# The first modulation chunk joined with the first projection, and a fourth chunk of latent tiles moved ahead of the context tiles

**Profile.** The page is one execution under the profiler, slowest core; times in us unless marked ns, Lnnn a source line. Parts: engine busy times, 40 slices in busy tenths (PEclk is TensorE's granted clock), DMA queues, the critical chain, the costliest instruction groups (busy, mean ns, idle before and its releaser), DMA issues. The chain is left out here.

```text
span 2945.4 us, 50832 instructions
## 1 busy us (share of the span) xinstructions
PE 2604.3 (88%) x11125; PEld 1613.2 (55%) x11126; DVE 1661.6 (56%) x3040; ACT 1308.0 (44%) x2072; POOL 506.6 (17%) x664
## 2 busy tenths in 40 slices
PE   4997999869999999999939798989699999999980
PEld 1443545436666666666614345644466666666650
DVE  1424653647666765656648306935566757665656
ACT  1114652126655654555513104632356656664541
POOL 0000000112222222222200000000122222222222
PEclk9998999989999999999969899999799999999995
DMA  7474001159978977876776301011588888887767
GB/s 279 185 313 135 1 27 58 72 196 351 341 272 304 339 276 273 290 282 239 281 291 214 122 0 61 1 49 72 221 299 331 328 291 326 330 320 268 276 235 294
DMA packets 143455, 651.13 MB, mean 221 GB/s; under 512 B 33556, under 2 KB 40724, under 8 KB 85140
## 3 DMA queue, kind: packets, MB, share of 16 engines
q1 hardware_dynamic: 80156, 423.94, 38.7%
q10 hardware_dynamic: 19704, 139.58, 13.3%
q0 software_dynamic: 43520, 86.68, 8.0%
HBM read 630.04 MB, written 91.32 MB: 245 GB/s over the span
## 5 line engine op out<-in xcount | busy, mean ns | idle before, releaser
L1925 PE MATMUL e_psH<-e_w13h,e_xh 128*128 x1184 | 592.9, 501 | 52.5 <-DVE e_w13l L2108 23.7
L2108 DVE TENSOR_TENSOR e_w13l<-ring,e_w13h x512 | 592.6, 1219 | 41.0 <-ACT e_w13h L2013 37.3
L1951 PE MATMUL e_psY<-ring,e_gt 128*128 x1184 | 564.4, 604 | 5.4 <-ACT e_gt L2026 5.4
L2013 ACT CAST e_w13h<-ring x512 | 497.8, 1042 | 83.2 <-issue 58.2
L1925 PE MATMUL e_psH<-e_w13l,e_xh 128*128 x1184 | 473.3, 400 | 0.0
L2121 DVE TENSOR_TENSOR e_xl<-e_psT,e_xh 128x512 fp32r<-128x512 f32 x296 | 197.8, 688 | 417.8 <-ACT e_xh L2033 269.5
L1911 PE MATMUL e_psT<-ident,e_xg 128*128 128x128 f32 x1184 | 323.2, 275 | 10.2 <-DMA e_xg<-h_rows,e_gidx 6.7
L1925 PEld LDWEIGHTS e_psH<-e_w13h,e_xh 128*128 128x128 f32 x1184 | 227.6, 192 | 169.1 <-issue 131.6
L1931 PE MATMUL e_psH<-e_w13h,e_xl 128*128 x1184 | 307.9, 402 | 0.0
L1951 PEld LDWEIGHTS e_psY<-ring,e_gt 128*128 128x128 f32 x1184 | 213.1, 190 | 162.4 <-issue 150.1
L2033 ACT CAST e_xh<-e_psT 128x512 fp32r<-128x512 f32 x296 | 169.5, 587 | 276.3 <-PE e_psT L1911 149.4
(11 more groups left out here) (295 smaller groups left out, 2872.4 us busy)
## 6 DMA issues: line engine op xcount, KB each, us to landing
ring<-in_exp_w SPq DMA_DIRECT2D x256, 1024.0 KB, 8.3
ring<-in_exp_w ACTq DMA_DIRECT2D x130, 1024.0 KB
p_lead<-in_ada_w SPq DMA_DIRECT2D x40, 1024.0 KB, 6.4
v<-y_rows SPq DMA_DIRECT2D x54, 512.0 KB, 5.3
f_Y<-y_rows SPq DMA_DIRECT2D x12, 1536.0 KB, 16.5
ring<-in_c_w_in SPq DMA_DIRECT2D x6, 2048.0 KB, 9.8
ring<-in_ada_w SPq DMA_DIRECT2D x8, 1024.0 KB, 16.5
ring<-in_sh_w SPq DMA_DIRECT2D x6, 1024.0 KB, 9.1
```

The lines of the kernel that those rows point to most:

```text
L1925: nc.tensor.matmul(psH[par][:], xh[par][:, k * P:(k + 1) * P], w[:, bass.DynSlice(half, 1), :, k, :], start=(k == 0 and i == 0), stop=False)
L1951: mm = nc.tensor.matmul(psY[:, c * 512:(c + 1) * 512], gt[par][:, k * P:(k + 1) * P], raw2[:, bass.DynSlice(half, 1), k, c * 512:(c + 1) * ...
L2013: nc.scalar.copy(w13h[:, bass.DynSlice(half, 1), :, k, :].rearrange("p o u k n -> p (o u) (k n)"), raw13[:, bass.DynSlice(half, 1), :, k, ...
L2108: nc.vector.tensor_tensor(low, raw, high.bitcast(F32), ALU.subtract).then_inc(w13_lo, 1)
```

**Timings so far.**

- median of three runs: 2968.63 us (2951.04 to 2970.68)
- profiled execution, time: 2947.22 us
- profiled execution, span: 2945.4 us
- mean granted TensorE clock: 0.951
- TensorE matmul busy: 2604.3 us (88%)
- VectorE busy: 1661.6 us (56%)
- ScalarE busy: 1308.0 us (44%)
- mean transfer rate over the span: 221 GB/s

**Computes.**

```python
mod = silu(c) @ ada_w[l] + ada_b[l]              # and mod_c from c_ctx, for context tokens
sh1, s1, g1, sh2, s2, g2 = split(mod, 6)
h = rms_norm(x, norm_g[l, 0]) * (1 + s1) + sh1   # x: 768 tokens by 1024
parts = h @ w_in                                 # width 1536 in layer 0, 3072 in layer 1
...
y = moe(...)                                     # eight routed rows and one shared row per token
x = x + g2 * rms_norm(y, norm_g[l, 3])
```

**Modification.**

`adaln` is gone; its work stands in `project`. The modulation weights land in five places, two of them in `p_lead` and three in the storage of `qt`, and the matmuls take their columns in an order by which four turns bring the result to the partitions of the turned tokens. Bias and gain are loaded in that layout and added there. Tokens are only scaled by their reciprocal root mean square before they are turned; scale and shift are applied after the turn, half of the blocks by ScalarE and half by VectorE, where ScalarE copied the whole tile before. Token statistics are taken tile by tile, those of the last three tiles beside the first items. In `renew`, chunk 3 of the four latent tiles stands ahead of the context tiles, whose chunks 2 and 3 follow, and the weights of chunk 3 are loaded after the rows of the fifth tile; gate, scale and shift are loaded after the nine rows of the first tile instead of after four.

```diff
-def adaln(nc, s, a):
...
+    SPOTS = 5
+    KH = KD // 2
...
-        bc = lead[:, 0:2, :].rearrange("p c (v d) -> p c v d", v=2)
+        spot = [lead[:, i, :] for i in range(2)] + [qt[:].rearrange("p h n -> p (h n)")[:, i * W:(i + 1) * W] for i in range(SPOTS - 2)]
+        cond = sb("cond", [P, 2, KD])
+        cexp, cden, crec = (sb(n, [P, 2, KD]) for n in ("cexp", "cden", "crec"))
+        biasT, gainT, modT = sb("p_biasT", [P, 2, KD]), sb("p_gainT", [P, KD]), sb("p_modT", [P, 2, 2, KD])
...
-            load_modulation(nc, s, sp, l, 0, bc, bc_in, range(2))
-            sp.dma_start(rope[:], a["k_rope"]).then_inc(const_in, 16)
-            sp.dma_start(gains[:, 0, :], a["a_q_norm"][0].partition_broadcast(P)).then_inc(const_in, 16)
-            sp.dma_start(gains[:, 1, :], a["a_k_norm"][0].partition_broadcast(P)).then_inc(const_in, 16)
+            x_tiles = a["x"].rearrange("o (t p) d -> p (o t) d", p=P)
+            sp.dma_start(cond[:, 0, :], a["c"].rearrange("o (p k) -> (o p) k", p=P)).then_inc(vec_in, 16)
+            sp.dma_start(cond[:, 1, :], a["c_ctx"].rearrange("(p k) -> p k", p=P)).then_inc(vec_in, 16)
+            for k in range(KD):
+                if k >= SPOTS:
+                    sp.wait_ge(first_mm, k - SPOTS + 1)
+                sp.dma_start(spot[k % SPOTS], steps(a["ada_w"][0])[:, k, 0:W]).then_inc(first_in[k % SPOTS], 16)
+            sp.dma_start(s.X[:, CT:CT + 1, :], x_tiles[:, 0:1, :]).then_inc(x_in[1], 16)
             for c, ch in enumerate(chunks):
                 if c >= RING:
                     sp.wait_ge(p_mm, sum(len(x["tiles"]) for x in chunks[:c - RING + 1]))
+                if c == 1:
+                    sp.dma_start(gains[:, 0, :], a["a_q_norm"][0].partition_broadcast(P)).then_inc(const_in, 16)
+                    sp.dma_start(gains[:, 1, :], a["a_k_norm"][0].partition_broadcast(P)).then_inc(const_in, 16)
+                    sp.dma_start(rope[:], a["k_rope"]).then_inc(const_in, 16)
+                    sp.dma_start(s.X[:, CT + 1:NT, :], x_tiles[:, 1:, :]).then_inc(x_in[2], 16)
...
+                pool.wait_ge(xrstd_ready, NT - 1)
...
-            dve.wait_ge(bc_in, 32)
-
-            def modulate(i):
+            def scaled(i):
+                t = front[i]
+                dve.wait_ge(xrstd_ready, max(1, i))
+                if i >= 2:
+                    dve.wait_ge(t_mm, i - 1)
+                nc.vector.tensor_scalar(hrow[i % 2], s.X[:, t, :], s.xrstd[:, t:t + 1], None, ALU.mult).then_inc(hrow_ready, 1)
+
+            def spread(i):
                 t = front[i]
                 cond = 1 if t < CT else 0
-                if i >= 2:
-                    dve.wait_ge(t_mm, i - 1)
-                link(nc.vector.scalar_tensor_tensor(hrow[i % 2], s.X[:, t, :], s.xrstd[:, t:t + 1], bc[:, cond, 1, :], ALU.mult, ALU.mult))
-                nc.vector.tensor_tensor(hrow[i % 2], hrow[i % 2], bc[:, cond, 0, :], ALU.add).then_inc(hrow_ready, 1)
+                dve.wait_ge(t_mm, i + 1)
+                for k in range(KH, KD):
+                    last = nc.vector.tensor_scalar(HT[:, k, t * P:(t + 1) * P], psT[i % 2][:, k * P:(k + 1) * P],
+                                                   modT[:, cond, 1, k:k + 1], modT[:, cond, 0, k:k + 1], ALU.mult, ALU.add)
+                last.then_inc(ht_dve, 1)
+
+            def first_modulation():
+
+                dve.wait_ge(first_mm, KD)
+                nc.vector.tensor_copy(mrow[0][:], psQ[1][:]).then_inc(mrow_ready, 1)
+                dve.wait_ge(vecT_in, 32)
+                dve.wait_ge(turned_mm, 1)
+                place = psQ[0][:].rearrange("p (k v h c) -> p v h k c", k=KH, v=2, h=2)
+                for c in range(2):
+                    for h in range(2):
+                        last = nc.vector.tensor_tensor(modT[:, c, :, h * KH:(h + 1) * KH], place[:, :, h, :, c],
+                                                       biasT[:, :, h * KH:(h + 1) * KH], ALU.add)
+                link(last)
+                nc.vector.scalar_tensor_tensor(modT[:, :, 1, :], modT[:, :, 1, :], 1.0, gainT[:].unsqueeze(1).to_broadcast([P, 2, KD]),
+                                               ALU.add, ALU.mult).then_inc(modT_ready, 1)
+                dve.wait_ge(modT_ready, 1)
...
             for i in range(2):
-                modulate(i)
+                scaled(i)
+            first_modulation()
+            for i in range(2):
+                spread(i)
             dve.wait_ge(const_in, 48)
...
                 if n + 2 < NT:
-                    modulate(n + 2)
+                    scaled(n + 2)
+                    spread(n + 2)
                 if ch["kind"] == "v":
...
-            def copy_rows(i):
+            junk = gain[:].rearrange("p m n -> p (m n)")[:, 0:D]
+
+            def statistics(first, n):
+
+                for t in range(first, first + n):
+                    link(nc.scalar.activation(junk, s.X[:, t, :], ACT.Square, accum_out=xss[:, t:t + 1]))
+                now = slice(first, first + n)
+                link(nc.scalar.activation(xlog[:, now], xss[:, now], ACT.Ln, scale=1.0 / D, bias=s.eps[:, 0:1]))
+                nc.scalar.activation(s.xrstd[:, now], xlog[:, now], ACT.Exp, scale=-0.5).then_inc(xrstd_ready, 1)
+
+            def spread(i):
                 t = front[i]
+                cond = 1 if t < CT else 0
                 act.wait_ge(t_mm, i + 1)
-                nc.scalar.copy(HT[:, :, t * P:(t + 1) * P], psT[i % 2][:].rearrange("p (k n) -> p k n", k=KD)).then_inc(ht_ready, 1)
-
+                for k in range(KH):
+                    last = nc.scalar.activation(HT[:, k, t * P:(t + 1) * P], psT[i % 2][:, k * P:(k + 1) * P], ACT.Identity,
+                                                scale=modT[:, cond, 1, k:k + 1], bias=modT[:, cond, 0, k:k + 1])
+                last.then_inc(ht_act, 1)
+
+            act.dma_start(s.X[:, 0:CT, :], a["ctx"].rearrange("o (t p) d -> p (o t) d", p=P)).then_inc(x_in[0], 16)
+            act.dma_start(s.ident[:], a["k_ident"]).then_inc(id_in, 16)
+            act.dma_start(biasT[:], a["ada_b"][0, 0:W].rearrange("(v p k) -> p v k", v=2, k=KD)).then_inc(vecT_in, 16)
+            act.dma_start(gainT[:], a["norm_g"][0, 0, :].rearrange("(p k) -> p k", k=KD)).then_inc(vecT_in, 16)
+            act.wait_ge(vec_in, 32)
+            nc.scalar.activation(cexp[:], cond[:], ACT.Exp, scale=-1.0).then_inc(cexp_done, 1)
+            act.wait_ge(eps_ready, 1)
+            act.wait_ge(x_in[0], 16)
+            statistics(0, CT)
+            act.wait_ge(x_in[1], 16)
+            statistics(CT, 1)
+            act.wait_ge(modT_ready, 1)
             for i in range(2):
-                copy_rows(i)
+                spread(i)
+            act.wait_ge(x_in[2], 16)
...
+                if n + CT + 1 < NT:
+                    statistics(n + CT + 1, 1)
                 if n + 2 < NT:
-                    copy_rows(n + 2)
+                    spread(n + 2)
                 act.wait_ge(p_mm, n + 1)
...
+            def first_piece(k):
+
+                pe.wait_ge(first_in[k % SPOTS], 16 * (k // SPOTS + 1))
+                place = spot[k % SPOTS].rearrange("p (v n h j) -> p v h n j", v=2, h=2, j=KH)
+                for j in range(4):
+                    mm = nc.tensor.matmul(psQ[1][32 * j:32 * (j + 1), :], s.silu[:, k, :], place[:, j // 2, j % 2, :, :],
+                                          start=(k == 0), stop=(k == KD - 1), tile_position=(0, 32 * j))
+                mm.then_inc(first_mm, 1)
+
+            def turn_modulation():
+
+                pe.wait_ge(mrow_ready, 1)
+                for k in range(KH):
+                    tr = nc.tensor.transpose(psQ[0][:, k * P:(k + 1) * P], mrow[0][:].rearrange("a (p k) -> a k p", k=KH)[:, k, :], s.ident[:])
+                tr.then_inc(turned_mm, 1)
+
+            pe.wait_ge(silu_step, 3)
+            for k in range(KD):
+                first_piece(k)
+                if k == KD - 3:
+                    pe.wait_ge(id_in, 16)
+                    turn_rows(0)
+                if k == KD - 2:
+                    turn_rows(1)
+            turn_modulation()
             for n, (c, t) in enumerate(items):
                 pe.wait_ge(w_at[c % RING], w_need(c))
-                pe.wait_ge(ht_ready, front.index(t) + 1)
+                pe.wait_ge(ht_act, front.index(t) + 1)
+                pe.wait_ge(ht_dve, front.index(t) + 1)
...
-    items = [(c, t) for t in range(CT, NT) for c in range(RING)] + [(RING - 1, t) for t in range(CT)]
-    items += [(c, t) for c in range(RING, len(chunks)) for t in front]
+    items = [(c, t) for t in range(CT, NT) for c in range(RING)] + [(RING, t) for t in range(CT, NT)]
+    items += [(c, t) for c in (RING - 1, RING) for t in range(CT)]
+    items += [(c, t) for c in range(RING + 1, len(chunks)) for t in front]
...
-    begin = [RING * i for i in range(lat)] + [RING * lat + i for i in range(CT)]
+    begin = [RING * i for i in range(lat)] + [RING * lat + 2 * i + 2 for i in range(CT)]
...
```

(68 more changed lines are left out.)

**After the run.** Faster: a run takes 1.2% less time than it did.

The changed kernel takes 2930.41 us (median of ten runs, 2909.36 to 2939.82) where the kernel before takes 2965.93 us (ten runs, 2944.97 to 2972.21). The ratio is 0.9878 with a 95% interval of 0.9856 to 0.9900: 1.2%, or 36 us, faster.

The account below looks back on a forecast made before the run. The prediction took two stretches with TensorE idle, the start and the renewal's last context tile, as what the change shortens. 22 + 2 + 15 = 39 us off 2968.63 gave 2929.6, put a little lower at 2927 us, range 2902 to 2945.

Parts of the forecast that it names:

- Start: Idle TensorE between last modulation matmul and first projection, plus first items' waits for turned rows: 22 and 2 us gone.
- the first term: First projection matmul near 36 us instead of 57.81, modulation ending near 30: 22 us gone.
- the second: First items, where TensorE waited 2.82 us for a turned row: VectorE hands rows over sooner, perhaps 2 us in all.
- The copy, turns, adds and spread: After the last modulation group: a copy, four turns, five small adds and the spread, about 5 us.
- the prediction's 2.5 MB behind the modulation: Tokens and projection weights that must land before the first projection, at about 2.7 us per MB.
- Renewal: Next layer's last context tile: four latent items, about 29 us of work, fill TensorE's idle time; gives 15 us.
- The three rows that the prediction named: At the last context tile: idle 13.07 us, then 1.15 us, then a first item of 8.74 us against 7.03.
- Loading gate and scale later: Renewal loads after the first tile's nine rows: moves bytes among transfers that total the same, given nothing.
- The strongest case against: Early weights and extra VectorE and ScalarE pieces delay context rows; wait returns whole, start gains 10 us: 2960 us; no separate chance.

**Why the prediction was right.**

The main cause of the gain: two stretches in which TensorE had nothing to run were shortened, and both gains reached the end. At the start, the 24.0 us between the last modulation matmul and the first projection became 5.6; at the opening of layer 1, the 13.07 us wait for the last context tile went. With the new start alone the kernel took 2935.72 us beside 2965.52, a ratio that stands for 24 us less (16 to 32); with the new opening of layer 1 (the renewal) alone 2950.47 us, a ratio that stands for 17 us less (7 to 26); with both, 36 us less (30 to 43). The prediction summed 39 us off the 2968.63 us of three runs, 2929.6 us, and put the likeliest time a little lower, at 2927; 2930.41 was measured. The sum was 3 us too large, and the three runs lay 3 us above the median of ten (2965.93); that the two cancel is luck.

- *Start, forecast 22 us at the first projection and 2 us in the first items, 24 in sum.* The first projection moved from 57.81 to 32.52 us, 25.3 us, and attention from 247.74 to 222.98, 24.8 us. The sum held, in part by luck: the first term was 3.3 us too small, and the second did not come. The modulation ended at 26.9 us rather than near 30. At the prediction's own 2.7 us per MB the 2 MB fewer ahead of it already give an estimated 28.4 (33.85 - 5.4), and its last transfers came about 2.45 us apart for 1 MB each. The copy, turns, adds and spread took 5.1 us (26.97 to 32.10), as forecast; the projection weights ended the wait, as the prediction's 2.5 MB behind the modulation had it. The first chunk's items of all six tiles gained 0.5 us rather than 2 (53.2 us against 53.7): TensorE's waits for turned rows there fell from 4.6 to 3.7 us, but the first item ran 9.42 us where it had run 7.13, in a stretch that began at a lowered clock. The items behind them took about 1 us more.
- *What of the start carried it.* Mostly the trip of the rows through HBM. Put back into the changed kernel as a detour, it moved the first projection from 32.52 to 49.98 us, though at 18.4 us it was dearer there than the 10.3 us that it took before the change. Issuing the projection weights only when scale and shift were ready moved the first projection to 37.85, and loading the latent tokens first to 36.66. The three can't be added, because they overlap on the transfers and each delay hides part of another. Applying scale and shift after the turn is what made the trip needless: scale and shift then differ by partition, where TensorE's four turns put them, and need no copy at every partition.
- *Renewal, forecast 15 us.* From the fourth item to the next attention the time fell by 14.5 us. The four latent items covered the wait for the last context tile, and their weights were resident. The three rows that the prediction named come to 15.9 us (13.07 idle, 1.15 idle, and 1.71 by which the next item was slow). VectorE, busy with the context rows, came 3.4 us late with rotated rows, which was not in the sum. What made up for most of it was not in the sum either: a second gap of 1.15 us, ahead of the other context tile's item, and a slow turn (1.97 us where it now takes 1.06) went too.
- *Loading gate and scale later, forecast 0 us.* It cost: 0.9 us between the two profiles, and with the old load order put back into the changed kernel 0.8 us came back. Five kernels with the new order took 69.7 to 74.2 us from the last expert matmul to the fourth item, three with the old 68.5 to 68.9. The argument was that equal bytes take equal time. They did not: from 17.5 to 31 us after the last expert matmul 391 to 401 GB/s moved with the old order and 330 to 343 with the new. With the old order gate and scale filled the time in which the next rows waited for a free buffer; with the new one they stood behind those rows. So the third chunk's weights, whose landing ends TensorE's wait, were issued 51.3 us after the last expert matmul instead of 50.1.
- *The strongest case against, a wait that returns whole and a start that gains only 10 us.* Neither came. The expert stage of layer 0 looked like a third: 12.4 us longer in the changed kernel's profile. But with the new start alone it took 846.7 us against 844.8 before. Over eight profiles the two kernels with the old start took 844.8 and 847.6, the six with the new one 846.1 to 861.2; so an early start need not lengthen the stage, and why three of the six were some 10 us longer stays open. This scatter is why a pair of profiles (23 us apart here) can't stand for the two medians (36 us).

The lengths of the stretches that the change touches add up to 24.8 + 14.5 - 0.9 = 38.4 us; the medians say 36, with an interval of 30 to 43.

The windows (busy time of each engine, granted clock, DMA share, GB/s) show the start as a whole. Before, in the modulation and in the stretch from its end to the first projection, and that stretch once more, divided where the reload is issued:

```profile
0.00:33.85 33.85, 15.48 (x64) 1.65 (x65) 0.63 (x4) 3.46 (x6) 1.48 (x8) 1.00 0.85 344
33.85:57.81 23.96, 3.85 (x16) 3.15 (x16) 8.73 (x8) 8.76 (x15) 4.40 (x2) 1.00 0.54 204
33.85:42.50 8.65, 0.00 (x0) 0.00 (x0) 1.38 (x2) 5.46 (x12) 0.00 (x0) 1.00 0.01 2
42.50:57.81 15.31, 3.85 (x16) 3.15 (x16) 7.35 (x6) 3.31 (x3) 4.40 (x2) 1.00 0.85 319
```

After:

```profile
0.00:26.90 26.90, 14.93 (x80) 3.44 (x81) 2.05 (x6) 4.20 (x9) 2.72 (x7) 1.00 0.94 380
26.90:32.52 5.62, 0.75 (x6) 0.56 (x5) 3.89 (x14) 4.55 (x12) 0.00 (x0) 0.81 0.98 358
```

In the second stretch of before no engine was busy for more than 8.8 of its 24.0 us. For its first 8.65 us nothing was transferred either (a share of 0.01): the finished rows waited for ScalarE, then for the store and the phase boundary. In the other 15.3 us the transfers were at 0.85 with the 2 MB reload and the projection weights; there it was bytes that the change took out or moved ahead. After, the transfers are at 0.94 and 0.98 of their time, so what is left of the start looks bounded by bytes.

**What to carry to other kernels.**

Look for stretches in which one step waits for the next and little runs beside it: a chain of store, phase boundary, reload and reshape there can be worth most of its length (18.4 of 24.0 us here). A value that is needed for each partition can often be turned on chip instead. Where a late tile leaves TensorE idle, move items of ready tiles ahead of it, and check that their weights can be resident by then. When reordering loads of equal bytes, ask which of them ends a wait and which of them fills a pause of the queue: the first must not move back, and the second can cost more in any other place.

**What the runs showed of the hardware.**

Two small stores and a 2 MB reload took 10.3 us in the kernel before (39.29 to 49.60) and 18.4 us as a detour beside the projection weights (29.94 to 48.38); the transfers were at 0.60 of their time in the first and at 0.97 in the second. The reload alone took 7.1 us from issue to use before (42.50 to 49.60, share 0.86) and 11.2 us in the detour (37.22 to 48.38). The Trainium skill, "DMA: Bandwidth & Descriptors", section "Anatomy of one DMA — SWDGE (gpsimd) path", gives about 2.0 us fixed plus the bytes at 436 GB/s for that path, by which 2 MB would take an estimated 6.8 us if the reload's two transfers of 1 MB share that rate. The reload before agrees, though SyncE issued it; the one in the detour does not.

TensorE's clock was lowered after short waits. In the changed kernel the granted clock averaged 0.81 in the 5.6 us ahead of the first projection, with TensorE busy for 0.75 us of them. The first 4.4 us of the first item ran at 0.50, the lower of the two levels, and the rest at nearly 1.00, so the item took 9.42 us where items at full clock take 7.03. The third item of the renewal took 10.02 us, at 0.71 on average, after a wait of 3.02 us for its weights in the kernel with the new renewal alone, and 7.14, at 1.00, after one of 2.46 in the changed kernel. Ahead of these 5.6 us the row of the clock can't be read: it says 1.00 both where a modulation group of the changed kernel took 1.93 us (at 8.68) and where one took 1.07 (at 25.84).
